# A hybrid decoder layer on eight cores: state products between the u blocks, and a static order made by a walk over four engine clocks

## The chip, the cores and the metric

The program runs on all 8 cores of one Trainium2 chip. The time is the device time of the slowest core in microseconds. Core pairs share a prompt sequence (each core computes the first half of it up to the state, and writes out its own half), and each core has 16 of the 128 sample rows. The cores exchange nothing; they share the HBM.

## The reference

One layer is computed for a prompt of 4 x 2048 tokens and for 128 sample rows, one token each. Cut to what matters:

```
h = rmsnorm(x); proj = h @ w_in            # q,k,v | gate | a,b | u
qkv = silu(causal_conv4(qkv)); q,k l2-normed
gated delta rule: prompt in 128-token chunks (triangular inverse by powers), state S per head
  sample rows:  S' = e^g S;  delta = (v - k^T S') * beta;  S = S' + k delta^T;  o = S^T q
o_a = rmsnorm(o) * silu(gate)
o_b = (trailing-window mean(u) - u) @ w_pool * scale        # windows 2, 4, 8, 16
x = x + rmsnorm(concat(o_a, o_b) @ w_out)
x = x + rmsnorm(square(relu(rmsnorm(x) @ w_up)) @ w_down)
outputs: y, new states, conv and pool tails
```

## The kernel before, in words

Activations lie with features on the 128 partitions; `hT` holds 16 feature blocks x 1040 tokens (1024 of the prompt half and 16 sample rows). Tokens are cut in three blocks of 347, 347 and 346 (`BLK`; smaller ones for the first half). Weights come in units of 128 x 4096 bf16 (1 MB) through four buffers `wbuf`, loaded by GpSimd's DMA queue; a unit is loaded when the one four before it is used up.

**Up to the output projection** three streams share the engines, and one list, `ORDER`, made at build time by `schedule()`, gives each engine its instructions in order: (1) the "F" stream, blocks of 16 matmuls (L737) in quarters, first the convolution blocks of the first half (0 to 83), then those of the core's own half and the gate blocks (84 to 143), then 24 u blocks with pooling products (L696) between them, and last, in the kernel before, the sample rows' work; (2) and (3) two "lanes", four heads each, which take 16 chunks of 128 tokens through some 25 to 29 TensorE steps each (L766 to L835; `P`, `Q`, `R` of the inverse are L835), with evictions on ScalarE (L1463, L1465) and VectorE (L1168) between them. An F block of the convolution is evicted by ScalarE (L1386), then three multiply-adds on VectorE (L999), a tanh on ScalarE (L1389) and a product on VectorE (L985), and stored by SyncE's queue.

The walk of the kernel before keeps one clock: `DEPS` has for each lane step the time after which its inputs are there, and a lane step is taken when that time is over, else a quarter of an F block.

**The two input norms** (8 groups of tokens each) lie in the same list: ScalarE squares (L1327), TensorE sums (L655), ScalarE takes Ln and Exp (L1339, L1341), and the product is made. For the first half VectorE makes it in 16 instructions (L958); for the second GpSimd multiplies first (L1653) and VectorE then (L962). Right behind each group TensorE has the a/b columns' product (L668, `ab`), which reads the normed group. Its first also waits for `w_c` at 32, which stands for two loads: `wab` and, behind the four weight units, `wpl`.

**The sample rows** follow the last u block: the states of four rows are loaded at a time, `r1` multiplies each of the 4 x 8 state matrices (f32) with two columns (L723), four times; `dl` and `fin` make delta and output; `os` (L726) sums squares.

**The output projection** is 48 groups of 16 matmuls (L869) in units of 256 columns, the three token blocks inside; each group has a sum of squares (L895). Then, for each block b: scale by the norm (L1228, `mid_scale`), add the residual on GpSimd (L1666), square on ScalarE (L1515), sum (L912), scale again into `hT` (L1238, `mid_h`). The MLP's first groups wait for `hT` of their block. VectorE's order there is scale 0, scale 1, h 0, scale 2, h 1, h 2. Then up and down groups of the MLP to the end.

Of the kernel before, what the change touches and what calls it, by code (L numbers as in the profile page):

```python
# [104 lines left out]
def frees(name):  # L105
    if name[0] in "PQR" and name[1:].isdigit():
# [19 lines left out]
def tables():  # L126
# [34 lines left out]
    def gate_units(hh):  # L161
        for u in H2:
            w = unit("in", base["gate"] + hh * 2 + u)
            for j in H2:
                for b in range(3):
                    block(w, "gate", 1, (hh * 2 + u) * 2 + j, j, b)

# [128 lines left out]
PET = {"ss": 0.5, "E": 1.1, "tr": 0.85}  # L296
DEPS = {
# [3 lines left out]
}  # L301
for _l in range(1, 6):
    DEPS["P%d" % _l] = (("Q%d" % (_l - 1), 1.0),)
    DEPS["Q%d" % _l] = (("P%d" % (_l - 1), 1.0),)
    DEPS["R%d" % _l] = (("P%d" % _l, 1.1), ("R%d" % (_l - 1), 1.2))


def schedule(fb, ntail, seq, need, gneed):
# [4 lines left out]
    end = [{}, {}]  # L313
# [1593 lines left out]
```

## Time and profile before

| | us |
|---|---|
| median of 3 runs | 2366.64 (2364.41 to 2393.77) |
| profiled execution | 2365.15 |
| its span, core 0 | 2363.5 (the eight cores: 2349.8 to 2363.5) |
| mean granted TensorE clock, core 0 | 0.915 |
| busy: TensorE, VectorE, ScalarE, GpSimd | 1914.0, 1115.8, 710.2, 595.5 |
| chain that ended last: TensorE, VectorE, issue, ScalarE, DMA | 62%, 16%, 9%, 6%, 4% |

The page's slices show TensorE at nine tenths or more from the MLP on, and between one and nine tenths before. What a change there is worth is read stage by stage: a row of windows gives busy time of each engine, the granted clock (1.00 is 2.4 GHz, 0.50 is 1.2 GHz) and DMA; a timeline row gives start, duration, what ran and, in brackets, how long its engine was idle before it and what ended that.

### The profile page before, as it was taken

To read this page: it belongs to the slowest core of one execution; us is meant where nothing else is said; L and a number is where in the kernel's file an instruction comes from. 1 tells how busy PE (TensorE), PEld (TensorE's weight loads), DVE (VectorE), ACT (ScalarE), POOL (GpSimd) and SP (SyncE) were. 2 spreads that over 40 slices of the span, in tenths; PEclk is the share of its full clock that TensorE was granted. 3 is DMA by queue.
4 is the path that set the end of the run, shared out by engine and by line. 5 is a ranking of instruction groups with operands and counts; after the bars stand their busy time and mean duration, and the time that the engine had idled before them with its cause. 6 is when DMAs were issued, how large, how long until landed. Compare 5 with 4: busy or idle time off the path is not lost.

```text
span 2363.5 us, 41575 instructions; the slowest of 8 cores (2349.8 to 2363.5 us)
## 1 busy us (share of the span) xinstructions
PE 1914.0 (81%) x14370; PEld 1282.7 (54%) x14370; DVE 1115.8 (47%) x2089; ACT 710.2 (30%) x1475; POOL 595.5 (25%) x660
## 2 busy tenths in 40 slices
PE   1665557788787778775979759999999999999994
PEld 1333335555555555443956436666666666666662
DVE  2555556677747775675110373333333323232357
ACT  1433455665445553443123322101001010101021
POOL 1003443644155535452100250202020202010011
PEclk9787779999999999997569879999999999999997
DMA  9224322113333233124213477454545454444636
GB/s 200 66 57 106 85 50 59 32 37 68 74 62 67 51 73 61 32 50 124 83 46 72 96 179 157 90 108 90 108 92 110 96 112 94 98 81 72 146 73 179
DMA packets 142264, 208.76 MB, mean 88 GB/s; under 512 B 47696, under 2 KB 122704, under 8 KB 127184
## 3 DMA queue, kind: packets, MB, share of 16 engines
q0 software_dynamic: 15584, 105.45, 25.2%
q1 hardware_dynamic: 126480, 100.65, 15.1%
q8 instruction: 125, 2.05, 0.4%
q14 instruction: 75, 0.61, 0.1%
HBM read 274.56 MB, written 38.27 MB: 132 GB/s over the span
## 4 chain that ended last, share of the span: by engine, by line
PE 62%; DVE 16%; issue 9%; ACT 6%; DMA 4%; POOL 2%; DVEq 1%; ACTq 0%; SPq 0%; POOLq 0%
PE pb L869 42%; PE pb L737 8%; PE pb L835 4%; DVE arena L999 4%; PE pb L723 2%; DMA wpl<-w_pool 2%; DVE arena L1168 2%; DVE arena L1228 1%; DVE arena L1292 1%; DVE arena L1017 1%; PE pb L771 1%; DVE hT L1238 1%; DVE hT L958 1%; DVE arena L985 1%; ACT arena L1389 1%
## 5 line engine op out<-in xcount | busy, mean ns | idle before, releaser
L869 PE MATMUL pb<-hT,wbuf 128*128 128x347 bf16 (+1 forms) x3840 | 577.3, 313 | 28.3 <-DVE hT L1238 26.9
L869 PEld LDWEIGHTS pb<-hT,wbuf 128*128 128x128 bf16 x3840 | 377.9, 98 | 224.5 <-issue 29.5
L869 PE MATMUL pb<-arena,wbuf 128*128 128x347 bf16 (+1 forms) x3072 | 468.3, 313 | 0.0
L869 PEld LDWEIGHTS pb<-arena,wbuf 128*128 128x128 bf16 x3072 | 300.3, 98 | 155.7
L737 PE MATMUL pb<-arena,wbuf 128*128 128x350 bf16 (+5 forms) x1920 | 336.4, 319 | 28.7 <-DVE arena L999 22.3
L1509 ACT ACTIVATE arena<-pb 128x347 bf16<-128x347 f32 (+1 forms) x192 | 88.2, 459 | 698.7 <-PE pb L869 698.7
L835 PE MATMUL pb<-arena 128*128 128x128 bf16 x2176 | 191.3, 231 | 107.9 <-DVE arena L1168 60.9
L1268 DVE TENSOR_TENSOR arena<-arena,pb 128x347 f32<-128x347 f32 (+1 forms) x336 | 172.3, 516 | 207.8 <-PE pb L869 207.8
L999 DVE SCALAR_TENSOR_TENSOR arena<-pb,pvh,arena 128x347 f32<-128x347 f32 (+3 forms) x360 | 205.2, 570 | 102.9 <-ACT arena L1386 83.1
L737 PEld LDWEIGHTS pb<-arena,wbuf 128*128 128x128 bf16 x1920 | 178.9, 99 | 121.7 <-issue 41.3
L835 PEld LDWEIGHTS pb<-arena 128*128 128x128 bf16 x2176 | 150.2, 104 | 169.3 <-issue 152.2
L1256 DVE TENSOR_TENSOR arena<-arena 128x347 bf16<-128x347 bf16 (+1 forms) x192 | 68.6, 363 | 356.1 <-ACT arena L1509 356.1
L1548 POOL DMA_DIRECT2D wbuf<-w_units x68 | 39.4, 580 | 669.3 <-PE pb L869 419.0
L1168 DVE TENSOR_TENSOR arena<-pb,arena 128x512 bf16<-128x512 f32 x192 | 131.7, 686 | 127.0 <-PE pb L835 121.6
L1463 ACT ACTIVATE arena<-pb 128x512 bf16<-128x512 f32 x192 | 114.7, 597 | 167.0 <-PE pb L835 165.7
L737 PE MATMUL pb<-hT,wbuf 128*128 128x344 bf16 (+1 forms) x768 | 154.7, 363 | 10.5 <-DVE arena L999 10.5
L985 DVE SCALAR_TENSOR_TENSOR arena<-arena 128x347 bf16<-128x347 f32 (+3 forms) x120 | 103.1, 859 | 121.9 <-ACT arena L1389 107.2
L1548 POOL DMA_DIRECT2D wbuf<-w_dunits x32 | 17.3, 540 | 402.6 <-PE pb L869 402.6
L737 PEld LDWEIGHTS pb<-hT,wbuf 128*128 128x128 bf16 x768 | 82.7, 112 | 61.8 <-issue 11.8
L1465 ACT ACTIVATE arena<-pb 128x512 bf16<-128x512 f32 x160 | 95.6, 598 | 37.8 <-PE pb L835 37.3
L1389 ACT ACTIVATE arena<-arena 128x347 f32<-128x347 f32 (+3 forms) x120 | 58.4, 487 | 115.5 <-DVE arena L999 115.1
L1386 ACT ACTIVATE arena<-pb,pvh 128x347 f32<-128x347 f32 (+3 forms) x120 | 64.6, 538 | 69.0 <-PE pb L737 69.0
(229 smaller groups left out, 1958.5 us busy)
## 6 DMA issues: line engine op xcount, KB each, us to landing
wbuf<-w_units POOLq DMA_DIRECT2D x68, 1024.0 KB, 8.4
wbuf<-w_dunits POOLq DMA_DIRECT2D x32, 1024.0 KB, 8.2
arena<-xm SPq DMA_DIRECT2D x8, 1040.0 KB, 5.6
arena<-xp SPq DMA_DIRECT2D x8, 1024.0 KB, 14.8
arena<-st_gdn SPq DMA_DIRECT2D x16, 512.0 KB, 4.2
o_gdn_s<-arena SPq DMA_DIRECT2D x16, 512.0 KB, 3.7
arena<-xr SPq DMA_DIRECT2D x16, 347.0 KB, 3.3
y_mid<-arena SPq DMA_DIRECT2D x2, 2776.0 KB, 16.4
```

Source lines behind the costliest of these rows:

```text
L737: ins = e.matmul(out=bk[:, 0:s["w"]], lhsT=wbuf[s["unit"] % 4][:, kc * 256 + s["j"] * 128:kc * 256 + (s["j"] + 1) * 128], rhs=src[:, kc, s ...
L835: ins = e.matmul(out=o4[h], lhsT=lt[:, h, :], rhs=rh[:, h, :], start=True, stop=True)
L869: ins = e.matmul(out=pb[b["pb"]][:, 0:n], lhsT=wbuf[s["unit"] % 4][:, kc * cols + s["j"] * 128:kc * cols + (s["j"] + 1) * 128], rhs=src[:, ...
L985: e.scalar_tensor_tensor(out=fo[cv % 2][:, 0:n], in0=th[v % 2][:, 0:n], scalar=1.0, in1=acc[v % 2][:, 0:n], op0=ALU.add, op1=ALU.mult).the ...
L999: e.scalar_tensor_tensor(out=acc[v % 2][:, 0:n], in0=bk[:, jj:jj + n], scalar=pvh[:, c:c + 1], in1=acc[v % 2][:, 0:n], op0=ALU.mult, op1=A ...
L1168: e.tensor_tensor(out=Tt[hh][1 - l % 2], in0=v4(t), in1=Tt[hh][l % 2], op=ALU.add).then_inc(gd[hh], 1)
L1256: e.tensor_tensor(out=uv, in0=uv, in1=uv, op=ALU.mult).then_inc(f_sq, 1)
L1268: e.tensor_tensor(out=dv, in0=dv, in1=pb[b["pb"]][:, 0:n], op=ALU.add).then_inc(f_dn, 1)
L1389: e.activation(out=th[v % 2][:, 0:n], in_=acc[v % 2][:, 0:n], func=AF.Tanh).then_inc(f_t, 1)
L1463: e.activation(out=Lm[hh][1 - int(nm[1]) % 2], in_=v4(t), func=AF.Copy).then_inc(ga[hh], 1)
L1465: e.activation(out=LTm[hh][1 - int(nm[1]) % 2], in_=v4(t), func=AF.Copy).then_inc(ga[hh], 1)
L1509: e.activation(out=blk(upT[s["G"] % 2], s["fc"], s["b"]), in_=pb[b["pb"]][:, 0:BLK[s["b"]][1]], func=AF.Relu).then_inc(f_re, 1)
```

## The change

It has five parts.

1. **The walk** keeps clocks for ScalarE, VectorE and GpSimd beside TensorE's (`free`), books every eviction on them with a cost of its own (`COST`), adds 0.2 for each hop between engines, and waits for banks (`frees`).
2. **The sample rows** move: `sn`, `gd`, `qk` between the last gate blocks, `r1` in 16 blocks of one row each between the u blocks (a state load of 512 KB each, two in flight, on SyncE's queue), `os` behind u block 21; only `sp` stays at the end.
3. **The input norms:** in the first, groups 3 to 7 get GpSimd's multiply by the norm and one VectorE instruction for the 16. The a/b products of the first half stand ahead of its block 14 (six) and 17 (two), those of the second half a group later. `wpl` and `brsT` are loaded at block 26, and the first a/b product waits for `wab` alone.
4. **The output projection:** its last four units run block by block, so that block 0 is complete after 32 groups of 48; its scale, residual and squares are put under the 16 groups left. VectorE's order becomes scale 0, h 0, scale 1, scale 2, h 1, h 2.
5. **Weight loads** of the first MLP units are placed between GpSimd's residual adds.

```
-    for kind, n in (("sp", 1), ("gd", 1), ("qk", 1), ("r1", 4), ("os", 1)):
-        for i in range(n):
-            block(None, kind, 1, i, 0, 0)
+    block(None, "sp", 1, 0, 0, 0)
...
+                if 1 <= nu <= 16:
+                    block(None, "r1", 1, nu - 1, 0, 0)
+                if nu == 20:
+                    block(None, "os", 1, 0, 0, 0)
...
-    for n8 in range(8):
-        w = unit("out", base["out"] + n8)
-        for j in H2:
-            for b in range(3):
...
+    for n8, j, b in ([(n8, j, b) for n8 in range(4) for j in H2 for b in range(3)] +
+                     [(n8, j, b) for b in range(3) for n8 in range(4, 8) for j in H2]):
...
+HOP = 0.2
+PET = {"ss": 0.5, "E": 1.3, "tr": 0.5}
+COST = {
+    "sqk": 1.06, "ssc": 0.16, "xe": 0.24, "ir": 1.04, "nk": 1.0, "al": 0.21, "aek": 0.21, "eq": 0.22, "DT": 0.6, "DA": 1.04, "DS": 1.2, "vb": 0.68, "km": 0.6,
...
+    def run(eng, dep, dur):
+        free[eng] = max(free[eng], dep + HOP) + dur
+        return free[eng]
...
+    def place(hh, it, t):
...
+        t += PET.get(nm, 0.43)
+        for eng, x in signals(ci, nm):
...
+            e_[ci, x] = run(eng, dep, COST.get(x, 0.6 if eng == "a" else 0.69))
+        return t
...
                 if half == 0 and c == 0:
-                    e.wait_ge(w_c, 32)
+                    e.wait_ge(w_c, 16)
...
-                        for tl in range(4):
-                            for h in range(8):
-                                n_ = tl * 8 + h
-                                ins = e.matmul(out=bk[:, n_ * 2:n_ * 2 + 2], lhsT=SS[i % 2][:, n_, :], rhs=kq2[:, h, i * 4 + tl, :], start=True, stop=True)
+                        for h in range(8):
+                            ins = e.matmul(out=bk[:, h * 2:h * 2 + 2], lhsT=SS[i % 2][:, h, :], rhs=kq2[:, h, i, :], start=True, stop=True)
...
+                elif half == 0:
+                    e.wait_ge(n_gx, i - 2)
+                    ins = e.tensor_tensor(out=hTp[:, :, 3 + 128 * g:131 + 128 * g], in0=xpb[g % 3],
+                                          in1=pvec[:, PV_PREMIX:PV_PREMIX + 16].unsqueeze(2).to_broadcast([128, 16, 128]), op=ALU.mult)
...
             mid_scale(0)
+            mid_h(0)
             mid_scale(1)
-            mid_h(0)
             mid_scale(2)
...
+                if b == 1 and f == 10:
+                    rsqrt(0, MS[0])
+                if b == 1 and f > 10:
+                    for p in ((0,), (1, 2), (3,), (4, 5), (6, 7))[f - 11]:
+                        x1_sq(0, p)
...
+                    if it[0] == "N" and g >= 3:
+                        e.wait_ge(n_rs, g + 1)
+                        e.tensor_tensor(out=xpb[g % 3], in0=xpb[g % 3], in1=nrs[g % 3][:, 0:128].unsqueeze(1).to_broadcast([128, 16, 128]),
+                                        op=ALU.mult).then_inc(n_gx, 1)
```

How the instructions move is seen on TensorE at three places. At the start (norm sums read `onesb`, a/b products `wab`, F blocks `wbuf`) the kernel before has

```order
L655 MATMUL pb<-arena,onesb 128x128 x48
L668 MATMUL pb<-wab,hT 128x16 x48
L737 MATMUL pb<-hT,wbuf 128x345 x48
L655 MATMUL pb<-arena,onesb 128x128 x16
L737 MATMUL pb<-hT,wbuf 128x345 x16
L668 MATMUL pb<-wab,hT 128x16 x16
L737 MATMUL pb<-hT,wbuf 128x345 x16
L655 MATMUL pb<-arena,onesb 128x128 x16
L737 MATMUL pb<-hT,wbuf 128x345 x16
L668 MATMUL pb<-wab,hT 128x16 x16
```

and the changed one, with its own line numbers,

```order
L762 MATMUL pb<-arena,onesb 128x128 x48
L843 MATMUL pb<-hT,wbuf 128x345 x48
L762 MATMUL pb<-arena,onesb 128x128 x16
L843 MATMUL pb<-hT,wbuf 128x345 x32
L762 MATMUL pb<-arena,onesb 128x128 x16
L843 MATMUL pb<-hT,wbuf 128x345 x32
L762 MATMUL pb<-arena,onesb 128x128 x16
L843 MATMUL pb<-hT,wbuf 128x345 x16
L843 MATMUL pb<-hT,wbuf 128x344 x48
```

The a/b product of three groups ahead of the first block, and each one behind a norm group, are gone from here.

In the second norm, one period from a/b product to a/b product stands before as

```order
L668 MATMUL pb<-wab,arena 128x16 x16
L737 MATMUL pb<-hT,wbuf 128x345 x4
L737 MATMUL pb<-hT,wbuf 128x344 x4
L785 MATMUL pb<-identb,arena 128x128 x4
L737 MATMUL pb<-hT,wbuf 128x344 x8
L835 MATMUL pb<-arena 128x128 x8
L655 MATMUL pb<-arena,onesb 128x130 x16
L737 MATMUL pb<-hT,wbuf 128x344 x8
L835 MATMUL pb<-arena 128x128 x12
L737 MATMUL pb<-hT,wbuf 128x344 x8
L835 MATMUL pb<-arena 128x128 x12
L668 MATMUL pb<-wab,arena 128x16 x16
```

and now as

```order
L774 MATMUL pb<-wab,arena 128x16 x16
L843 MATMUL pb<-hT,wbuf 128x344 x8
L843 MATMUL pb<-hT,wbuf 128x345 x12
L941 MATMUL pb<-arena 128x128 x8
L762 MATMUL pb<-arena,onesb 128x130 x16
L843 MATMUL pb<-hT,wbuf 128x345 x4
L843 MATMUL pb<-hT,wbuf 128x344 x8
L774 MATMUL pb<-wab,arena 128x16 x16
L843 MATMUL pb<-hT,wbuf 128x344 x8
L941 MATMUL pb<-arena 128x128 x12
```

There a norm sum was followed by 16 further F matmuls before the a/b product that needs it; now the a/b product between two norm sums is that of the group before, and fewer lane steps (rows without `wbuf`, `onesb`, `wab`) stand in the period.

The sample rows' state products (128x2) stand behind the last u block before,

```order
L835 MATMUL pb<-arena 128x128 x12
L800 MATMUL pb<-Sbf,arena 128x128 x4
L835 MATMUL pb<-arena 128x128 x8
L723 MATMUL pb<-arena 128x2 x32
L835 MATMUL pb<-arena 128x128 x8
L723 MATMUL pb<-arena 128x2 x32
L835 MATMUL pb<-arena 128x128 x4
L804 MATMUL pb<-arena 128x128 x4
L809 MATMUL pb<-arena 128x128 x4
L814 MATMUL pb<-arena 128x128 x4
```

and now between the u blocks (128x361, 128x362), the first of 16 here:

```order
L843 MATMUL pb<-arena,wbuf 128x362 x32
L924 MATMUL pb<-identb,arena 128x128 x4
L895 MATMUL pb<-arena 128x128 x4
L941 MATMUL pb<-arena 128x128 x4
L829 MATMUL pb<-brsT,hT 128x2 x8
L941 MATMUL pb<-arena 128x128 x8
L843 MATMUL pb<-arena,wbuf 128x361 x4
L941 MATMUL pb<-arena 128x128 x8
L899 MATMUL pb<-Sbf,arena 128x128 x4
L843 MATMUL pb<-arena,wbuf 128x361 x4
L941 MATMUL pb<-arena 128x128 x12
L843 MATMUL pb<-arena,wbuf 128x361 x4
```

Each group of 32 became four of 8, with lane steps and a u block between one and the next.

## Rows read from the trace of the kernel before

**Rows 1.** Windows by stage, core 0: PE, PEld, DVE, ACT, POOL busy, clock, DMA share, GB/s.
```profile
57.90:203.00 145.10, 88.87 (x596) 54.30 (x593) 73.40 (x180) 57.51 (x87) 3.67 (x5) 0.80 0.32 75
203.00:364.50 161.50, 86.87 (x767) 59.63 (x766) 86.56 (x108) 78.48 (x121) 66.29 (x44) 0.74 0.24 67
364.50:931.00 566.50, 455.20 (x4168) 307.18 (x4168) 386.23 (x712) 293.69 (x645) 261.28 (x325) 0.97 0.28 59
931.00:1092.00 161.00, 120.45 (x1036) 79.54 (x1035) 109.67 (x186) 70.68 (x171) 71.05 (x86) 0.93 0.20 38
1092.00:1214.40 122.40, 86.17 (x517) 75.90 (x515) 35.72 (x78) 25.68 (x66) 21.96 (x26) 0.55 0.37 103
1214.40:1338.00 123.60, 123.16 (x816) 80.62 (x816) 0.66 (x2) 38.98 (x97) 4.33 (x8) 0.98 0.36 69
1338.00:1411.00 73.00, 30.20 (x160) 16.15 (x160) 67.01 (x84) 25.24 (x42) 46.70 (x24) 0.67 0.67 175
```

**Rows 2.** Timeline of the start: start, duration, instruction [idle before <-releaser].
```profile
5.28 2.14 POOL L1548 DMA_DIRECT2D wbuf<-w_units  x4
...
24.48 8.49 DVE L958 SCALAR_TENSOR_TENSOR hT<-arena,pvec_sb 128x128 bf16<-128x128 f32 x32 [4.11 <-ACT arena L1341]
...
56.51 1.43 PE L668 MATMUL pb<-wab,hT 128*128 128x16 bf16 x48 [30.52 <-DMA wpl<-w_pool]
```

**Rows 3.** The weight buffers' view of the same start, its last line.
```profile
DMA to landing us min/median/max: 19.2/31.5/45.1
```

**Rows 4.** TensorE's waits, 57.9 to 364.5 us: in total, times, longest.
```profile
PE pb L668 <- DVE arena L962: 39.2, 8, 9.3
PE pb L668 <- DVE hT L958: 36.6, 5, 8.3
```

**Rows 5.** GpSimd's timeline: first and last of eight multiplies of the second norm.
```profile
201.46 4.21 POOL L1653 TENSOR_TENSOR arena<-arena 128x2080 f32<-128x2080 f32 x1 [7.35 <-ACT arena L1341]
...
345.42 4.22 POOL L1653 TENSOR_TENSOR arena<-arena 128x2080 f32<-128x2080 f32 x1 [7.44 <-ACT arena L1341]
```

**Rows 6.** Timeline of one period of the second norm, three of its engines.
```profile
217.01 1.10 PE L655 MATMUL pb<-arena,onesb 128*128 128x130 bf16 x16
...
220.48 4.22 POOL L1653 TENSOR_TENSOR arena<-arena 128x2080 f32<-128x2080 f32 x1
...
222.30 2.78 DVE L985 SCALAR_TENSOR_TENSOR arena<-arena 128x341 bf16<-128x341 f32 x1 [6.28 <-ACT arena L1389]
...
227.82 2.44 DVE L962 TENSOR_TENSOR arena<-arena,pvec_sb 128x2080 bf16<-128x2080 f32 x1
...
230.41 0.57 PE L668 MATMUL pb<-wab,arena 128*128 128x16 bf16 x16 [9.28 <-DVE arena L962]
```

**Rows 7.** TensorE's waits, 364.5 to 1092 us, the longest.
```profile
PE pb L835 <- DVE arena L1168: 41.7, 51, 4.0
```

**Rows 8.** TensorE's timeline from the last u block to the output projection.
```profile
1101.71 1.32 PE L696 MATMUL pb<-arena,wpl 128*128 128x347 bf16 x4 [9.49 <-DVE arena L1024]
...
1139.38 13.76 PE L723 MATMUL pb<-arena 128*128 128x2 f32 x64
...
1186.69 1.01 PE L835 MATMUL pb<-arena 128*128 128x128 bf16 x8
...
1196.57 0.27 PE L726 MATMUL pb<-sqs,onesb 128*128 128x128 bf16 x1 [2.69 <-DVE sqs L1108]
...
1214.39 1.90 PE L869 MATMUL pb<-hT,wbuf 128*128 128x347 bf16 x6 [1.43 <-DVE hT L1162]
```

**Rows 9.** Timeline between the output projection and the MLP, VectorE's.
```profile
1339.14 35.17 DVE L1228 SCALAR_TENSOR_TENSOR arena<-arena,pvec_sb,brsT 128x347 f32<-128x347 f32 x32 [0.42 <-ACT brsT L1494]
...
1376.01 8.02 DVE L1238 SCALAR_TENSOR_TENSOR hT<-arena,pvec_sb,brsT 128x347 bf16<-128x347 f32 x16 [1.27 <-ACT brsT L1494]
...
1396.45 14.33 DVE L1238 SCALAR_TENSOR_TENSOR hT<-arena,pvec_sb,brsT 128x347 bf16<-128x347 f32 x16 [1.27 <-ACT brsT L1494]
```

**Rows 10.** DMA issues, page part 6: the state loads of the later stage.
```profile
arena<-st_gdn SPq DMA_DIRECT2D x16, 512.0 KB, 4.2
```

More of the change, by code:

```diff
@@ L166, in gate_units @@
                     block(w, "gate", 1, (hh * 2 + u) * 2 + j, j, b)
+                    n += 1
+                    if hh and n == 5:
+                        block(None, "sn", 1, 0, 0, 0)
+                    if hh and n == 9:
+                        block(None, "gd", 1, 0, 0, 0)
+                        block(None, "qk", 1, 0, 0, 0)
     half_units(0, 0, "kv")
@@ L174, in tables @@
     pend = []
+    nu = 0
     for u in range(4):
@@ L237, in group @@
         return b
-    for n8 in range(8):
-        w = unit("out", base["out"] + n8)
-        for j in H2:
-            for b in range(3):
-                x = group(w, st="out", i=len(out))
-                out.append(dict(bank=x["idx"], unit=w, f=n8 * 2 + j, j=j, b=b, new=(j == 0 and b == 0)))
+    wo = [unit("out", base["out"] + n8) for n8 in range(8)]
+    for n8, j, b in ([(n8, j, b) for n8 in range(4) for j in H2 for b in range(3)] +
+                     [(n8, j, b) for b in range(3) for n8 in range(4, 8) for j in H2]):
+        x = group(wo[n8], st="out", i=len(out))
+        out.append(dict(bank=x["idx"], unit=wo[n8], f=n8 * 2 + j, j=j, b=b, new=(j == 0 and b == 0)))
     def ups(G):
@@ L383, in schedule @@
             order.append(("L", hh) + it)
-            if it[1] not in ("ld", "sq"):
-                t += PET.get(it[1], 0.43)
-            end[hh][it] = t
+            t = place(hh, it, t)
             ptr[hh] += 1
@@ L914, in mid_ss, with out_ss @@
                 ins.then_inc(z_ss, 1)
-            mid_ss(0)
+            def out_ss(b, f):
+                c0, n = BLK[b]
+                e.wait_ge(o_ev, 2 * (OI[f, b] + 1))
+                ins = e.matmul(out=pb[5 + b][:, 0:n], lhsT=onesb[:], rhs=osq[:, f, c0:c0 + n], start=(f == 0), stop=(f == 15))
+                if f == 15:
+                    ins.then_inc(o_ss, 1)
+            for s in OUT:
+                b, f = s["b"], s["f"]
+                ff(s, mixT, 16, 256)
+                if f < 8:
+                    if b == 2 and f >= 2:
+                        for x in range(3):
+                            out_ss(x, f - 2)
+                    continue
+                if b and f < 10:
+                    out_ss(b - 1, f + 6)
+                if f == 8:
+                    out_ss(b, 6)
+                elif f == 9:
+                    out_ss(b, 7)
+                else:
+                    out_ss(b, f - 2)
+                if (b, f) == (2, 9):
+                    mid_ss(0)
+            out_ss(2, 14)
+            out_ss(2, 15)
             for i, s in enumerate(UP[:24]):
@@ L1089, in sample @@
                 elif nm == "qkm":
-                    e.wait_ge(f_mm, max(s["k"] for s in FB if s["kind"] == "pool" and s["ch"] < 6) + 1)
                     w("qsc")
@@ L1656, in _ @@
             nfirst = UP[0]["unit"] + 4
-            for i in range(NIN + 4, nfirst):
+            for i in range(NIN + 4, NIN + 8):
                 load(i)
@@ L1662, in _ @@
                     q = b * 8 + p
+                    for j, at_q in enumerate(UPL):
+                        if at_q == q:
+                            load(NIN + 8 + j)
                     fv = ffa[:, 2 * p:2 * p + 2, c0:c0 + n]
```

316 lines of the change are left out of this document (201 added, 115 removed), and 5 rows, old and new, of tables (COST, DEPS).

## The prediction

> **What bounds the kernel now.** I read the windows by stage first, since an edit is worth what its own stage gives [rows 1]. In the output projection TensorE is busy for 123.16 of 123.6 us, and the page's slices show the same for the MLP: nothing there can be won, and the change only reorders the one. Ahead of it TensorE is busy for 88.87 of 145.1 us in the first half's blocks up to 23, 86.87 of 161.5 in the second norm, 455.20 of 566.5 in the lanes' main part, 120.45 of 161 in the u blocks, 86.17 of 122.4 in the tail, and 30.20 of 73 between projection and MLP. VectorE is nowhere full except in that last one (67.01 of 73). So the upper part is bound by the order in which one engine waits for another, and each wait must be named.
>
> The timeline of the start shows TensorE idle for 30.52 us until `wpl` has landed, with VectorE done with three groups at 24.48 + 8.49 = 33.0 [rows 2]. TensorE's waits then give 39.2 us in 8 waits and 36.6 us in 5 for the a/b products (L668) [rows 4]. In the tail the clock is 0.55 and the four state products take 13.76 us each [rows 1, 8].
>
> **Start.** The first a/b product no longer stands before block 0, so block 0 waits for three groups (33.0) and weight unit 0. The four units land 19.2 to 45.1 us after issues from 5.28 on [rows 2, 3]; the first to land is there at 24.5, the median one at about 37. I take 33.0, as unit 0 is issued first: TensorE starts 56.5 - 33.0 = 23 us earlier. Units 1 to 3 are needed by blocks 2, 4 and 6, and the last is there at about 52, when block 6 is due. Bounds: 19 (the median landing) and 24.
>
> **First norm.** Groups 3 to 7 no longer stop TensorE at their a/b product: 36.6 us of waits go at most. But the path to `hT` gets a GpSimd multiply. Its like on 2080 columns takes 4.21 us [rows 5], and the VectorE instruction behind it 2.44 where 16 took 8.49 / 2 = 4.25 a group [rows 2, 6]. The next things late are VectorE's own: a product L985 took 2.78 us, not its half, while GpSimd multiplied [rows 6], so VectorE saves 4.25 - 2.44 = 1.8 and loses about 2.3 a group. No F block waits for these groups before block 8. I leave 1.7 us a group of the 7.3 saved: 5 x 5.6 = -28. Bounds 0 and -36.6.
> Of the port the Trainium skill (SBUF — State Buffer, the part on the shared port pair) says that a VectorE instruction with two SBUF inputs and a GpSimd one that reads SBUF exclude each other for the whole instruction; the 2.78 us row agrees. Taken at its worst, VectorE would stand 4.2 us a group, not 2.3, and the term would be -18.
>
> **Second norm.** Eight multiplies start at 201.46 to 345.42, so a period is 143.96 / 7 = 20.57 us [rows 5]. In the one shown the sum starts at 217.01, GpSimd ends at 224.7, VectorE starts its part at 227.82, and the a/b product starts at 230.41: 13.4 us, and the next square waits for the block behind [rows 6]. Now TensorE goes on with the next F block at once. What then sets the period is the loop over the other engines: sum 1.1, Ln and Exp with their function tables to 220.5 (3.5 from the start), GpSimd 4.2 (7.7), VectorE 2.4 (10.1), and some 3 for the block's product and the next square: 13 us, and 14 with the few lane steps left. 8 x 6.6 gives -53, and with the edge of the last group -55. Bounds: -39.2 (only the waits go) and -61 (13 us).
> The price: by the order, lane 0 was near the end of its third chunk at block 39, and now is near the end of its first. Two chunks fall into the next stage.
>
> **Lanes.** Two chunks more. TensorE is busy 455 us in this stage [rows 1] for some 22 chunks beside 104 blocks of 2.4 (a projection group of 2.6 without its sum of squares); that makes about 9 us of TensorE a chunk, and at the stage's 80% 10 to 11 of time: +21. Against it stands the new walk. TensorE waited 41.7 us in 51 waits for VectorE's L1168 alone, the most of any [rows 7], and 455.20 of 566.5 leaves 111 us idle. A walk that books VectorE's time should not put a lane step where its eviction queues; I take a fifth of the idle time, -21. Sum 0. Bounds -60 (half of the idle time, less the chunks) and +50.
>
> **U blocks.** They take in 16 state products. A group of 32 (two passes each, 64 records) took 13.76 us at the clock 0.50 [rows 1, 8], thus 3.44 a row, and 1.7 at 1.00. TensorE's clock was 0.93 among the u blocks [rows 1], so 16 x 1.7 = 27. The stage has 161 - 120.45 = 40.5 us idle, and a product waits for nothing but a load issued two products (some 15 us) before; loads of 512 KB landed in 4.2 us later on [rows 10]. SyncE's queue holds only lane loads behind it. I let half of the 27 hide, and add 2 for the small sample instructions: +15. Bounds 0 and +57 (3.44 a row, none hidden, 2 more).
>
> **Tail.** 122.4 us before. Left are: the wait for the last pooling input, 9.49 [rows 8]; the six pooling products and `sp`, about 5; the lane from the end of chunk 14, about 7.5, its transposes and first products of chunk 15, about 4; and from P0 of chunk 15 at 1186.69 to the projection at 1214.39, 27.7, less about 3 for `os` (2.69 us of wait) [rows 8]. Sum 50.7, with a chip of `sp`'s wait 52: -70. Bounds -60 and -80.
>
> **Between projection and MLP.** A group takes 123.6 / 48 = 2.6 us. Block 0's sums are complete 14 groups, 36 us, before the end (call it zero). One group later the scale starts: 35.17 / 2 = 17.6 us for 16 [rows 9], then the last add and square, 24; the sum of block 0 stands behind group 42 (at 21), so TensorE waits 3 and takes 2.5. The projection ends at 42.5. `hT` of block 0 took 8.02 us [rows 9] and is ready at 39, so the MLP starts at once, where TensorE was busy for only 30.20 of 73 us [rows 1]. But scale 1 now follows h 0: 41 to 59, scale 2 to 67 or 75, h 1 (14.33 with GpSimd beside it [rows 9]) to 82 or 90. Block 0 of the MLP is done at 64 to 71, so about 15 us idle come back there. Block 1 starts at 86; before it started 73 us behind the end of the projection [rows 1], at 36 + 73 = 109. That is -23. Bounds -10 and -30.
>
> **Sum.** -23 - 28 - 55 + 0 + 15 - 70 - 23 = -184. From the profiled execution's 2365.15 that is 2181, and I say **2180**; the median of 2366.64 is 1.5 above that execution, well inside what a measurement can tell. About 2% (47 us) is what separates a change from none.
>
> **The rivals.**
> (a) **Forecast**, 0.55: 2130 to 2230.
> (b) **The walk is better than I allow**, 0.13: the lanes gain 60 and the u blocks hide all products: 2181 - 60 - 15 = 2106, say 2110. For it: every engine had slack in the lanes. Against: any list in fixed order waits where one duration differs from its table.
> (c) **The clock falls among the u blocks**, 0.10. During the state products TensorE was busy for 14 of 14 us at 0.50 [rows 1], so these matmuls alone did not bring the clock back. If spreading them holds it at 0.50, the stage's 120.45 us at 0.93 become 224, with 55 of products 279, against my 176: +100, 2280. Against: the u blocks alone ran at 0.93 with a quarter of their time idle, and their long matmuls now stand between the products.
> The Trainium skill (TensorE: Matmul & The Clock Gate, the part on oscillation) has thin matmuls with pauses between them fall back again and again to the slow level; by it this rival is the one to fear.
> (d) **The order is worse in the lanes**, 0.15: the three streams packed closer, idle time up by 40% (45 us) instead of down: 2181 + 66 = 2247.
> (e) **State loads late**, 0.04: three us a product, 48: 2229.
> (f) **Slower than before**, 0.03: the walk takes lane steps too early by its hop of 0.2. The place is each lane step on TensorE from the first chunk to the last, 2 lanes x (8 x 25 + 8 x 29) = 864 of them, and everything behind one in its queue stands. Now the largest kind waits 41.7 / 51 = 0.8 us where it waits. From 184 / 864 = 0.21 us more a step the gain is gone; at 0.35 it costs 302: 2483. Against: evictions have a cost in the new table, and the old one used like sums.
> That the change does not do what it says I exclude: the order shows the moves.
>
> The range takes (a), most of (b) and (d), (e), and the near side of (c): **2110 to 2270**. Faster by over 2%: 0.93; within 2%, 0.04, mainly (d) and (c) together; slower 0.03.
>
> **What would show it.** The first F block at 33 (not 56.5). GpSimd's multiplies of the second norm 13 to 14 us apart. Lanes from the last multiply to the first u block about as long as before. State products of 1.7 us (3.4 would be (c)) and a u stage of some 176 us. 52 us from its end to the projection. The MLP's first group right behind the projection, then a gap of 15 us before its block 1. The forecast is wrong if the multiplies stay 20 us apart, or if TensorE's waits in the lanes grow.

## The result and the profile after

The changed kernel takes **2229.67 us** (median of 4, 2228.55 to 2231.74) against 2366.13 for the kernel before beside it: a ratio of 0.9399, 95% interval 0.933 to 0.9467 (the ratio is of means, in which the kernel before has one execution of 2393.77; the two medians give 0.942). In some executions of any of these kernels one die shows a lower granted clock and takes longer; the ratios and rows in this text leave such dies and executions out. The forecast was 2180 with a range of 2110 to 2270. The time is 50 us above the forecast, inside the range, and at the very edge of the case that I called likeliest (2130 to 2230).

The profiled execution took 2229.26 us, its span 2227.7 on core 3; before it was 2365.15 and 2363.5 on core 0. The spans differ by 135.8. The table cuts both at the first eviction of a block, which lies a few us from the window edges of [rows 1]; each column adds up to the span within 0.2 us. The last four columns are the experiments below; each is of the slowest core of its profile, and E2's of core 7.

| stage (us) | before | after | after − before | E1 old walk | E2 walk alone | E3 a/b back | E4 square early |
|---|---|---|---|---|---|---|---|
| to block 0 | 62.7 | 37.5 | −25.2 | 37.8 | 63.1 | 37.8 | 38.9 |
| blocks 0 to 23 (first norm) | 140.4 | 126.3 | −14.1 | 122.1 | 142.3 | 136.9 | 123.6 |
| blocks 24 to 38 (second norm) | 161.5 | 111.0 | −50.5 | 124.2 | 150.4 | 143.0 | 90.9 |
| block 39 to the u blocks (lanes) | 569.2 | 599.3 | +30.1 | 597.0 | 587.5 | 600.6 | 595.8 |
| u blocks | 159.2 | 180.2 | +21.0 | 222.4 | 127.8 | 179.2 | 180.2 |
| tail, to the projection | 126.4 | 55.2 | −71.2 | 24.9 | 155.7 | 54.7 | 55.1 |
| projection, to block 1 of the MLP | 199.9 | 165.8 | −34.1 | 171.2 | 197.7 | 167.9 | 174.5 |
| rest of the MLP | 944.3 | 952.4 | +8.1 | 961.0 | 944.7 | 960.5 | 948.0 |
| span | 2363.5 | 2227.7 | −135.8 | 2260.6 | 2369.4 | 2280.6 | 2206.8 |

Two single cores differ by chance as well: within the one execution of the changed kernel the lanes take 589.6 to 599.3 us, the rest of the MLP 946.7 to 958.1. So the same cuts were made on all eight cores, and these are the differences of their medians:

| stage (us) | after − before | E1 − after | E3 − after | E4 − after |
|---|---|---|---|---|
| to block 0 | −24.5 | +1.3 | +1.6 | +1.8 |
| first norm | −16.7 | +2.6 | +12.8 | −1.7 |
| second norm | −50.0 | +12.4 | +31.2 | −20.3 |
| lanes | +31.5 | +5.0 | +1.2 | −1.9 |
| u blocks | +22.7 | +34.8 | −0.5 | −1.0 |
| tail | −71.9 | −30.0 | 0.0 | −0.1 |
| projection, to block 1 | −32.9 | +2.7 | +0.6 | +0.1 |
| rest of the MLP | +8.9 | +3.0 | +3.5 | +1.1 |

The windows by stage of the changed kernel, core 3, with the columns of [rows 1] (stretch, its length, then busy time of PE, PEld, DVE, ACT, POOL, granted clock, DMA share, GB/s):

```profile
0.00:32.80 32.80, 5.63 (x49) 4.95 (x50) 15.58 (x57) 9.03 (x11) 6.11 (x29) 1.00 0.93 209
32.80:163.00 130.20, 88.26 (x639) 55.21 (x640) 63.68 (x105) 56.45 (x86) 26.13 (x12) 0.83 0.47 107
163.00:274.00 111.00, 67.34 (x563) 46.52 (x561) 71.56 (x79) 56.24 (x79) 48.93 (x27) 0.78 0.43 108
274.00:582.00 308.00, 245.90 (x2300) 165.08 (x2300) 212.50 (x401) 175.66 (x358) 135.16 (x167) 0.94 0.25 51
582.00:874.00 292.00, 245.90 (x2097) 162.57 (x2098) 190.64 (x355) 138.32 (x334) 139.98 (x177) 0.95 0.33 68
874.00:1055.00 181.00, 154.35 (x1335) 110.74 (x1333) 111.28 (x219) 75.52 (x180) 75.58 (x90) 0.92 0.35 83
1055.00:1107.00 52.00, 25.60 (x200) 17.37 (x201) 22.00 (x43) 19.33 (x52) 15.84 (x19) 0.59 0.19 47
```

Three things are to be seen against [rows 1]. In the second norm TensorE is busy for 67.34 of 111 us where it was 86.87 of 161.5: less work in the stage, since lane steps moved out of it, and fewer waits. In the lanes it is busy for 245.90 + 245.90 = 491.8 us where it was 455.20, 36.6 more. And the tail, where the clock was lowest (0.55), has 25.60 us of TensorE in it instead of 86.17.

TensorE's waits of the changed kernel, for the two norms (32 to 274 us), then for the lanes (274 to 874): who waits for whom, us in total, times, the longest.

```profile
PE pb L762 <- ACT arena L1449: 61.9, 13, 7.8
PE pb L843 <- DVE arena L1121: 14.4, 6, 7.5
...
PE pb L843 <- DVE arena L1121: 29.5, 27, 5.0
PE pb L872 <- POOL arena L1708: 21.3, 7, 8.7
PE pb L891 <- DVE arena L1260: 16.7, 13, 2.2
```

The 39.2 and 36.6 us for the a/b products of [rows 4] are gone. In their place TensorE now waits for the norm's square (L1449 on ScalarE), in 13 waits of up to 7.8 us, in front of the sum of squares (L762); 41.4 us in 7 of them lie in the second norm and 20.5 in 6 in the first. L1121 is VectorE's convolution step.

### The profile page after: what moved, and what is told of

It is laid out like the page before. It is cut to its first block, busy times and chain, and to the rows that moved or that the text cites. A ratio compares the mean times of both kernels' runs of the same rounds, so it can differ in the third digit from the quotient of the medians.

```text
span 2227.7 us, 41589 instructions; the slowest of 8 cores (2215.1 to 2227.7 us)
## 1 busy us (share of the span) xinstructions
PE 1898.8 (85%) x14370; PEld 1260.4 (57%) x14370; DVE 1089.8 (49%) x2026; ACT 705.8 (32%) x1477; POOL 606.1 (27%) x665
## 4 chain that ended last, share of the span: by engine, by line
PE 61%; DVE 12%; issue 9%; ACT 7%; DMA 5%; POOL 4%; DVEq 0%; SPq 0%; ACTq 0%; POOLq 0%
PE pb L975 43%; PE pb L843 8%; PE pb L941 5%; DVE arena L1121 4%; DMA arena<-xr 2%; DVE arena L1414 1%; DMA sc_kT<-arena 1%; DVE arena L1139 1%; DVE arena L1107 1%; PE pb L877 1%; ACT arena L1449 1%; PE pb L829 1%; DMA arena<-xp 1%; DVE arena L1353 1%; ACT arena L1511 1%
## 5 line engine op out<-in xcount | busy, mean ns | idle before, releaser
L975 PEld LDWEIGHTS pb<-hT,wbuf 128*128 128x128 bf16 x3840 | 377.9, 98 | 199.9 <-issue 4.7
L843 PE MATMUL pb<-arena,wbuf 128*128 128x350 bf16 (+5 forms) x1920 | 345.6, 325 | 37.7 <-DVE arena L1121 27.1
L843 PEld LDWEIGHTS pb<-arena,wbuf 128*128 128x128 bf16 x1920 | 181.5, 101 | 137.6 <-issue 53.5
L1121 DVE SCALAR_TENSOR_TENSOR arena<-pb,pvh,arena 128x347 f32<-128x347 f32 (+3 forms) x360 | 205.4, 571 | 67.2 <-ACT arena L1508 45.6
L941 PE MATMUL pb<-arena 128*128 128x128 bf16 x2176 | 186.7, 226 | 48.3 <-DVE arena L1291 13.9
L941 PEld LDWEIGHTS pb<-arena 128*128 128x128 bf16 x2176 | 142.2, 101 | 110.7 <-issue 95.2
L843 PE MATMUL pb<-hT,wbuf 128*128 128x344 bf16 (+1 forms) x768 | 148.4, 356 | 30.9 <-DVE arena L1121 16.8
L1291 DVE TENSOR_TENSOR arena<-pb,arena 128x512 bf16<-128x512 f32 x192 | 130.7, 687 | 87.7 <-PE pb L941 83.5
L1107 DVE SCALAR_TENSOR_TENSOR arena<-arena 128x347 bf16<-128x347 f32 (+3 forms) x120 | 101.6, 847 | 83.0 <-ACT arena L1511 63.2
L843 PEld LDWEIGHTS pb<-hT,wbuf 128*128 128x128 bf16 x768 | 82.6, 111 | 85.1 <-issue 34.7
L762 PE MATMUL pb<-arena,onesb 128*128 128x128 bf16 (+1 forms) x256 | 26.3, 284 | 82.0 <-ACT arena L1449 73.5
```

The lines of the kernel that those rows point to most:

```text
L843: ins = e.matmul(out=bk[:, 0:s["w"]], lhsT=wbuf[s["unit"] % 4][:, kc * 256 + s["j"] * 128:kc * 256 + (s["j"] + 1) * 128], rhs=src[:, kc, s ...
L941: ins = e.matmul(out=o4[h], lhsT=lt[:, h, :], rhs=rh[:, h, :], start=True, stop=True)
L975: ins = e.matmul(out=pb[b["pb"]][:, 0:n], lhsT=wbuf[s["unit"] % 4][:, kc * cols + s["j"] * 128:kc * cols + (s["j"] + 1) * 128], rhs=src[:, ...
L1107: e.scalar_tensor_tensor(out=fo[cv % 2][:, 0:n], in0=th[v % 2][:, 0:n], scalar=1.0, in1=acc[v % 2][:, 0:n], op0=ALU.add, op1=ALU.mult).the ...
L1121: e.scalar_tensor_tensor(out=acc[v % 2][:, 0:n], in0=bk[:, jj:jj + n], scalar=pvh[:, c:c + 1], in1=acc[v % 2][:, 0:n], op0=ALU.mult, op1=A ...
L1291: e.tensor_tensor(out=Tt[hh][1 - l % 2], in0=v4(t), in1=Tt[hh][l % 2], op=ALU.add).then_inc(gd[hh], 1)
```

## Why the second norm came out and the first did not

GpSimd's multiplies of the second norm, the first and the last of eight:

```profile
162.29 4.22 POOL L1796 TENSOR_TENSOR arena<-arena 128x2080 f32<-128x2080 f32 x1 [3.63 <-ACT arena L1463]
...
266.44 4.23 POOL L1796 TENSOR_TENSOR arena<-arena 128x2080 f32<-128x2080 f32 x1 [10.53 <-ACT arena L1463]
```

The period is (266.44 − 162.29) / 7 = 14.9 us, where it was 20.57 [rows 5] and 13 to 14 was forecast. What sets it is seen in ScalarE's timeline of one period (start, duration, instruction, and in brackets the idle time ahead of it and who ended it):

```profile
205.73 1.28 ACT L1461 ACT_TABLE_LOAD   x1 [1.30 <-PE pb L762]
207.02 0.37 ACT L1461 ACTIVATE arena<-pb,epst 128x130 f32<-128x130 f32 x1
...
214.48 0.49 ACT L1511 ACTIVATE arena<-arena 128x342 f32<-128x342 f32 x1 [4.45 <-DVE arena L1121]
...
216.26 1.95 ACT L1449 ACTIVATE arena<-arena 128x2080 bf16<-128x2080 f32 x1
220.49 1.28 ACT L1461 ACT_TABLE_LOAD   x1 [2.28 <-PE pb L762]
```

The next square (216.26) stands on ScalarE behind the tanh of a block (214.48), which waited 4.45 us for VectorE. TensorE meanwhile stands 5.96 us in front of the sum, at 218.46. So the loop that is left is square, sum, root; it runs through the block's own chain of copy, convolution and tanh. And it runs through GpSimd's multiply too, though the block's product and convolution do not read its result. In the period after this one:

```profile
222.70 4.23 POOL L1796 TENSOR_TENSOR arena<-arena 128x2080 f32<-128x2080 f32 x1 [10.53 <-ACT arena L1463]
...
227.22 1.92 DVE L1121 SCALAR_TENSOR_TENSOR arena<-pb,pvh,arena 128x341 f32<-128x341 f32 x3
```

The root is followed by the multiply (222.70 to 226.93). VectorE's product L1107 of the block (224.53, shown in the last section) takes 2.77 us in place of 0.50 and ends at 227.30; the convolution stands behind it (227.22 to 229.14), then the tanh (229.23), the square (231.01), the sum (233.21), and the next root's table load at 235.24, which is 14.75 after the one at 220.49. So 2.3 us of the period are that product. The forecast's loop had GpSimd, VectorE and "some 3 for the block's product and the next square"; how these hang together it left open, and the period came out 0.9 above its upper 14.

The first norm has two blocks in such a loop, and the same link between them. ScalarE's timeline over one group, and VectorE's:

```profile
46.81 1.28 ACT L1461 ACT_TABLE_LOAD   x1
...
51.42 1.28 ACT L1511 ACT_TABLE_LOAD   x1 [2.11 <-DVE arena L1121]
...
53.11 1.89 ACT L1449 ACTIVATE arena<-arena 128x2048 bf16<-128x2048 f32 x1
...
58.29 0.49 ACT L1511 ACTIVATE arena<-arena 128x342 f32<-128x342 f32 x1 [2.85 <-DVE arena L1121]
58.79 1.28 ACT L1461 ACT_TABLE_LOAD   x1
```

```profile
53.63 2.29 DVE L1080 TENSOR_TENSOR hT<-arena,pvec_sb 128x2048 bf16<-128x2048 f32 x1 [2.29 <-POOL arena L1792]
...
56.27 1.93 DVE L1121 SCALAR_TENSOR_TENSOR arena<-pb,pvh,arena 128x342 f32<-128x342 f32 x3
```

From one table load for the root to the next is 58.79 − 46.81 = 12.0 us. In it ScalarE idles for 2.11 + 2.85 = 4.96, both times for a convolution of VectorE. The second of these (56.27) stands in VectorE's queue behind the scaling L1080, which itself waited 2.29 us for GpSimd's multiply and held whatever was behind it. The forecast had looked at GpSimd and VectorE alone; it neither counted ScalarE's two function-table loads of 1.28 a group nor asked what was queued behind the instruction that waits for GpSimd. It allowed 1.7 us a group; its own figures for VectorE, a loss of 2.3 against a saving of 1.8, do not give that number.

## The experiments

Each was timed against the kernel before on one chip, in three rounds.

**E1, the old walk in the changed kernel.** Everything else of the change stays (a/b products later, state products among the u blocks, the new order between projection and MLP). The edit puts the table of fixed latencies back in place of the engine clocks:

```
     def ready(hh):
         ci, nm = seq[ptr[hh]]
-        if nm in ("ld", "sq"): return 0.0
-        ... (engine clocks)
+        r = 0.0
+        for dep, lat in DEPS.get(nm, ()):
+            r = max(r, end[hh].get((ci, dep), 0.0) + lat)
+        if nm in ("KS", "QS") and ci:
+            r = max(r, end[hh].get((ci - 1, "KV"), 0.0) + 2.2)
+        return r
     def fready():
+        return 0.0
```

> The changed kernel with the order made by the walk of the kernel before (one clock, the old table of lags); the placing of sample rows, norms and projection stays. Theory A, the new walk is worth about nothing: what it saved in the second norm by holding lane steps back it paid in the lanes, as chunks that moved. Then the time is 2215 to 2245, GpSimd's multiplies of the second norm lie 17 us or more apart and the stretch from the last of them to the first gate block is 20 us or more shorter than the changed kernel's 308. Theory B, the walk is a part of the gain: 2260 or more, longer in the lanes and the u blocks alike.

Measured: 2262.2 us, ratio 0.9543 (0.9519 to 0.9568). The changed kernel's ratio is 0.9399 (0.933 to 0.9467); the walk is worth about 33 us in this company. That is the time of the second expectation (2260 or more); the multiplies stand 16.7 us apart, (275.34 − 158.34) / 7, just under the 17 of the first. By the slowest cores none of it is in the lanes (597.0 against 599.3) and the first norm is 4.2 worse with the new walk; the medians of eight cores do not bear either out. By them the new walk gives 12.4 us in the second norm, 5.0 in the lanes, 4.8 in u blocks and tail together, 2.6 in the first norm, and 7.0 in what is left. The windows of E1, core 7, second norm, two of lanes, u blocks:

```profile
159.90:284.10 124.20, 80.99 (x716) 57.33 (x715) 84.76 (x101) 71.23 (x107) 67.23 (x45) 0.81 0.38 99
284.10:582.60 298.50, 230.64 (x2146) 156.48 (x2145) 201.49 (x379) 164.11 (x331) 121.17 (x151) 0.94 0.24 51
582.60:881.10 298.50, 239.15 (x2098) 160.04 (x2097) 187.32 (x355) 139.46 (x335) 139.91 (x177) 0.97 0.32 66
881.10:1103.50 222.40, 176.17 (x1478) 126.68 (x1476) 123.41 (x244) 88.00 (x208) 88.49 (x104) 0.84 0.28 67
```

Read with the number of instructions, the lanes tell more than their length. The old walk ran 716 matmul records in the second norm and 2146 + 2098 = 4244 in the lanes; the new one 563 and 2300 + 2097 = 4397. So the new walk leaves 153 records out of the norm, does them in the lanes, and needs hardly longer there: TensorE is busy for 469.79 of 597.0 us (0.787) with the old walk, for 491.8 of 600.0 (0.820) with the new one; on the other cores the two shares are within 0.005 of these. And E1's waits in the lanes (the same view as above) have at their head

```profile
PE pb L961 <- DVE arena L1311: 40.5, 36, 6.2
PE pb L863 <- DVE arena L1141: 26.2, 29, 4.0
```

where L1311 is the lane step that is L1291 in the changed kernel and L1168 in the one before ([rows 7]: 41.7 in 51, the u blocks included; 34.3 in 42 in the lanes alone). With the new walk this kind is 3.3 us in 4. The waits that I expected the walk to remove are removed; that the stage is hardly shorter is the work that it takes in. In the u blocks the granted clock is lower with the old walk: 0.84 on this core and 0.84 to 0.90 on the eight, against 0.87 to 0.92 with the new one. A part of what the new walk gives there is clock, and no run separates it from the order.

**E2, the new walk alone.** The kernel before with the new walk's clocks, its blocks, products and queues as they were (costs for the products in their old form: one allowance of 9.0 us a product of four rows in place of 1.8 a row).

```
-PET = {"ss": 0.5, "E": 1.1, "tr": 0.85} ... DEPS = {...}
+HOP = 0.2 ... COST = {...}; AFTER = {...}; USES = {...}
     norm_at[25 + 2 * g, 3] = [("NM", g, 2), ("AB", 1, g)]     (as before)
```

> The kernel before with the new walk alone; norms, a/b products, sample rows and projection as before. Theory A, the walk is worth about nothing: 2345 to 2390 beside 2366. Theory B, the walk is a part of the gain by itself: 2330 or less, with TensorE's waits in the lanes below the 149 us of the kernel before.

Measured: ratio 1.0 (0.9988 to 1.0013). Alone the walk is worth nothing, to 3 us. Yet the parts moved (core 7): second norm 161.5 to 150.4, lanes 569.2 to 587.5, u blocks 159.2 to 127.8, tail 126.4 to 155.7. What it takes from one stage it pays in the next. TensorE's share in the lanes rises here too (482.1 of 587.6, 0.820, where it was 0.804), and in the lanes the waits of TensorE for L1168 fall from 34.3 us in 42 to 3.6 in 5, while those for the convolution grow from 22.3 to 32.9. E2 with E1 shows that the walk's 33 us are had only together with the other parts; it can't be given a term of its own in a sum. Which part makes the room (the a/b product off TensorE's path, or the state products out of the tail) no run separates.

**E3, the a/b products back where they were.** Everything else as in the changed kernel.

```
-        norm_at[25 + 2 * g, 3] = [("NM", g, 2)]
-        if g: norm_at[25 + 2 * g, 2] = [("AB", 1, g - 1)]
+        norm_at[25 + 2 * g, 3] = [("NM", g, 2), ("AB", 1, g)]
-    pre[4] = [("N", 3, 2), ("N", 4, 0)]
+    pre[4] = [("N", 3, 2), ("N", 4, 0), ("AB", 0, 3)]
     ... (and so for groups 0 to 2 ahead of block 0, and 4 to 7)
```

> The changed kernel with the a/b products at their old places, behind the norm group they read, in both norms; the first still waits for its own small load alone. Theory A, these products stood in TensorE's way, and moving them gave the 50 us of the second norm and the 14 of the first: 2230 plus 50 to 65, thus 2280 to 2295, with multiplies 20 us apart. Theory B, the second norm got shorter because fewer lane steps stand in it: 2235 to 2250, multiplies 15 to 17 us apart. The start stays at 33 us in both.

Measured: ratio 0.9656 with a wide interval (0.9484 to 0.9827), since it rests on three executions, of 2280.19, 2282.16 and 2298.9. The ratio alone proves little; the profile decides here. TensorE's waits of 37 to 318 us:

```profile
PE pb L771 <- DVE arena L1081: 73.4, 8, 10.9
PE pb L771 <- DVE hT L1077: 37.1, 5, 8.7
```

The five waits of 36.6 us in the first norm are back (37.1 in 5), and the eight of the second are 73.4 where they were 39.2 [rows 4]. The first norm's stage is 10.6 longer and the second's 32.0; the start is 37.8 against 37.5 although three a/b products stand ahead of block 0 again. So of the start's −25 us the moved product earns at most 1.6 here (the medians): it is the wait for `wpl` that went [rows 2], and this wait is away in E3 as well. The multiplies stand 18.9 us apart, (305.58 − 173.20) / 7, near the 20 of the first expectation; the second (2235 to 2250, and 15 to 17 apart) is out. But the first asked for 50 and 14 us in the two norms, and they gave 32 and 11: in the second norm E3 is still 18.5 below the kernel before, with 550 matmul records in the stage where there were 767. In the first norm, taking away 37 us of waits gave 10.6. Between E3 and the changed kernel the waits for the square grow there from 6.1 us in 3 to 20.5 in 6, those for the convolution from 10.9 in 4 to 14.4 in 6, and one of 7.0 for the scaling L1080 is new. That is the missed step of the first norm, undone and measured.

**E4, the square earlier.** The issue of the square and sum for the next group is moved ahead on ScalarE and TensorE, and in the first norm the square too gets a place of its own between two quarters of a block.

```
-        norm_at[24 + 2 * g, 1] = [("NM", g, 0)]
+        if g == 0:
+            norm_at[24, 1] = [("NM", 0, 0)]
...
+        norm_at[25 + 2 * g, 2] = ... + ([("NM", g + 1, 0)] if g < 7 else [])
-    pre[4] = [("N", 3, 2), ("N", 4, 0)]
+    pre[4] = [("N", 3, 2)];  norm_at[3, 2] = [("N", 4, 0)]
```

> The changed kernel with ScalarE's square of each norm group ahead of the tanh of the block in front, thus in the time in which ScalarE waits for VectorE. Theory A, the norms' loop runs through ScalarE's order (square, sum, Ln and Exp, then tanh behind VectorE's three multiply-adds), and the square leaves it: 5 groups by 2 us and 8 groups by 4 us, 2180 to 2200. Theory B, the loop is set by GpSimd's multiply and what VectorE holds behind it: the squares run earlier but the multiplies stay 14.5 us or more apart, and the time is 2220 to 2232.

Measured: 2207.48 us (fastest 2204.54), ratio 0.9306 (0.9279 to 0.9333), the best kernel of this study. Against the changed kernel's ratio that is 0.0093, or 22 us, and the spans say 20.9; the two intervals overlap between 0.933 and 0.9333, the times themselves (2204.54 to 2208.31 and 2228.55 to 2231.74) do not. It lies between the two expectations, 2180 to 2200 and 2220 to 2232: the loop through ScalarE's order is borne out in the second norm, with 20 us of the 32 that were expected, and the second expectation in the first norm. The second norm is 20.1 us shorter and shows why:

```profile
160.97 4.22 POOL L1799 TENSOR_TENSOR arena<-arena 128x2080 f32<-128x2080 f32 x1 [2.94 <-ACT arena L1466]
...
246.45 4.23 POOL L1799 TENSOR_TENSOR arena<-arena 128x2080 f32<-128x2080 f32 x1 [7.39 <-ACT arena L1466]
```

(246.45 − 160.97) / 7 = 12.2 us a period instead of 14.9, and the waits for the square in the stage fell from 41.4 us in 7 to 17.9 in 5. The lanes are not longer for it (−3.5, −1.9 by the medians), so this was not paid there. The 8.7 us that the table shows lost up to block 1 of the MLP, and the 4.4 gained behind, are of the single core: six of E4's eight cores take 165.7 to 166.3 us up to block 1, and the medians differ by 0.1 and 1.1. In the first norm E4 gains 2.7 us (1.7 by the medians) and no period: two multiplies of GpSimd still stand 12.0 apart (48.65 and 60.65), with ScalarE

```profile
48.84 1.90 ACT L1452 ACTIVATE arena<-arena 128x2048 bf16<-128x2048 f32 x1
...
57.94 0.49 ACT L1514 ACTIVATE arena<-arena 128x342 f32<-128x342 f32 x1 [4.67 <-DVE arena L1124]
58.44 1.28 ACT L1464 ACT_TABLE_LOAD   x1
```

Counted from the root's table load of the same group (46.44 here, 46.81 in the changed kernel), the square starts 2.4 us behind it instead of 6.3, ScalarE then waits longer for the convolution (0.32 and 4.67 where it was 2.11 and 2.85), and the next root's load comes 12.0 us behind the first in both. So in the first norm the square does not bind: TensorE waited for it because it was the last to come, and something else comes last when it is gone. The link that remains in both traces is the convolution behind `hT`'s scaling on VectorE, behind GpSimd. That this detour is what costs is argued from the timelines, not shown: the kernel with VectorE scaling alone, which would show it, was not run.

## Why the prediction held, and where its steps missed

**Start, −23, measured −25.2.** TensorE's first F block starts at 32.77 where 33.0 was forecast; three groups on VectorE set it, and no weight unit. E3 adds that the moved a/b products have next to no share in it.

**First norm, −28, measured −14.1: missed.** The step that failed is "I leave 1.7 us a group of the 7.3 saved", a loss counted only on VectorE. The loop of a group closes over ScalarE (two table loads, tanh, square) and over the convolution queued behind the scaling that waits for GpSimd. It takes 12.0 and 11.3 us. TensorE's waits in the stage were 36.6 us for the a/b products, 10.5 for the convolution, 5.8 for the square and 3.3 for one other, 56.2 in all; now they are 20.5 for the square, 14.4 for the convolution and 7.0 for a scaling, 41.9. So 36.6 went and 22 came back elsewhere. The bounds (0 and −36.6) held it, and the −18 that the forecast gives as its worst case was nearer than its −28.

**Second norm, −55, measured −50.5.** That the a/b product stood in TensorE's way, and that a loop over the other engines then sets the period, is as forecast. E3 gives +32.0 for the a/b products alone, and E1 another 13 for the walk. The period is 14.9 against 14. What the forecast did not have is the order of the loop: the square behind the tanh, which E4 takes out for another 20.1, and the product held beside GpSimd's multiply.

**Lanes, 0, measured +30.1: missed.** Forecast: +21 for two chunks moved in, −21 for the walk. The chunks moved as forecast: 4397 matmul records against 4168 are 229 more, two chunks' worth. But TensorE is busy for 36.6 us more, not 18. The larger part of the difference is not the price of the work, it is the clock. 455.20 us at 0.97 are 441.5 us of full clock, 491.8 at 0.945 (the mean of 0.94 and 0.95) are 464.8: 23 us of work and 13 of lower clock. These windows differ a little from the stage; cut at the evictions on all eight cores, and with each busy stretch taken at its own clock, the work is 443.2 and 463.9 in the median (no core is more than 1.3 from it). That is 20.7 us of work, near the 18, in 33.9 us of busy time, so 13 us are the lower clock again. At the stage's share of 0.804 before, 33.9 us are 42 of time. Against that stands the better use, 0.820 for 0.804: 491.8 / 0.804 − 600 = 12 us. So 42 − 12 = 30 where 21 − 21 was forecast. The step that failed is "at the stage's 80% 10 to 11 of time": it priced the chunks at the old clock, and the sum has no term for a lower one, which cost 13 us of busy time, 16 of the stage. The walk's −21 is near by itself: against E1's share, 0.787, it is 491.8 / 0.787 − 600 = 25 us, and the waits for L1168 went (E1 has them). But with the old walk the rest of the change brings the share down from 0.804 to 0.787, about 13 us, and for that the sum had no term either. TensorE's idle time is 108 us where it was 111; another wait of VectorE, L843 for L1121 (29.5 in 27), and one of GpSimd (21.3 in 7) head the list now. Why the clock is lower stays open: it was 0.97 to 0.99 on the eight cores before, and it is 0.94 to 0.96 here, 0.95 to 0.96 in E1 and 0.95 to 0.97 in E2, so it came down with the walk alone and with the rest alone.

**U blocks, +15, measured +21.0.** The products are

```profile
L829 PE MATMUL pb<-brsT,hT x256: 168/251/352, 876.9 to 1018.3; 128*128 128x2 f32 x128
...
876.94 1.90 PE L829 MATMUL pb<-brsT,hT 128*128 128x2 f32 x16
```

(the first row: shortest, median and longest of 256 matmuls in ns, first and last start; the second: one product in TensorE's timeline). Fifteen of the sixteen products take 1.84 to 1.92 us, not 1.7, at a granted clock of 0.98 to 1.00; the last one takes 3.52 at 0.50. That is 32 for sixteen, and about a third of it hid. Half of 32 in place of half of 27 accounts for 2.5 us of the 6 that the step was too kind, the share that hid for the rest. No wait for a state load stands in TensorE's list of the stage, so rival (e) did not come. Rival (c) came for that one product alone:

```profile
1013.07 0.38 PE L941 MATMUL pb<-arena 128*128 128x128 bf16 x4 [2.70 <-DVE arena L1291]
1014.32 1.01 PE L941 MATMUL pb<-arena 128*128 128x128 bf16 x8 [0.87 <-ACT arena L1587]
1015.13 3.52 PE L829 MATMUL pb<-brsT,hT 128*128 128x2 f32 x16
```

The stage's clock came down a little, to 0.92 where it was 0.93 (0.87 to 0.92 on the eight cores, 0.92 to 0.95 before). By the Trainium skill (TensorE: Matmul & The Clock Gate, the part on oscillation) thin matmuls with pauses between them fall back to the slow level again and again. Here they stand between long ones, and the trace shows little of it: 0.98 to 1.00 under fifteen of them. With the old walk's order around the same sixteen products (E1) the stage had 0.84, so the order bears on it.

**Tail, −70, measured −71.2.** From the last u eviction to the projection's first matmul (1104.98) it is 51 us where 50.7 to 52 were worked out. The wait for the last pooling input is 6.86 instead of 9.49 [rows 8]. The number is partly luck: the forecast gives the walk no part in this term, and the walk moved 30.3 us into the tail and 42.2 out of the u blocks in the changed kernel (30.0 and 34.8 by the medians). Tail and u blocks together, −55 forecast and −50.2 measured, are the fairer reading.

**Between projection and MLP, −23, measured −26.0** (−34.1 up to block 1, +8.1 behind it). Scale 1 behind `hT` of block 0 and scale 2 ahead of `hT` of block 1 stand as forecast:

```profile
1220.77 7.94 DVE L1363 SCALAR_TENSOR_TENSOR hT<-arena,pvec_sb,brsT 128x347 bf16<-128x347 f32 x16 [3.69 <-ACT brsT L1616]
...
1245.53 13.03 DVE L1353 SCALAR_TENSOR_TENSOR arena<-arena,pvec_sb,brsT 128x346 f32<-128x346 f32 x16 [1.27 <-ACT brsT L1616]
...
1260.26 7.95 DVE L1363 SCALAR_TENSOR_TENSOR hT<-arena,pvec_sb,brsT 128x347 bf16<-128x347 f32 x16 [1.27 <-ACT brsT L1616]
```

Scales 1 and 2 took 13 us each and not 17.6, and `hT` of block 1 took 7.95 where I allowed 14.33 with GpSimd beside it. In exchange the sum for block 1 stood in the middle of TensorE's first MLP groups and stopped it for 4.67 us at once and 9.8 in 5 waits. The forecast let TensorE idle some 15 us in front of block 1, and put nothing behind it. In front the waits came to 11.2 (with 1.4 for `hT`), so block 1 started earlier than forecast, −34.1 for −23; behind it the sum for block 2 stopped TensorE for another 5.7 us in 4 waits, and the clock there was 0.94 for 80 us where it was 1.00. That is most of the +8.1. The two stages have to be read together.

**The sum.** Measured by stage: −25.2 − 14.1 − 50.5 + 30.1 + 21.0 − 71.2 − 26.0 = −135.9, against −184. The 48 us between are 30 of the lanes and 14 of the first norm, with 6 of the u blocks and 4.5 of the second norm against 6 of three others. Rival (d), a worse order in the lanes with 45 us more of idle time, is wrong in its mechanism though its number (2247) was near: idle time was 108 us for 111, and the clock was lower.

**What stays open.** Parts 2, 4 and 5 of the change (sample rows, order of the projection, places of the weight loads) were not undone one by one; their terms rest on the stages before and after. Beyond that: whether the GpSimd detour costs or saves in the first norm (argued above), why the granted clock in the lanes is lower, which part leaves the walk its room, how the cost grows with the number of state products (doubling them was not tried), and whether the walk's allowance of 0.2 us a hop is best. The rest of the MLP takes between 944.3 and 961.0 us in six kernels that all share its code, and 946.7 to 958.1 on the cores of one of them; so no claim of less than 10 us on one stage of one core is to be trusted without the other cores.

## To carry to other kernels

An instruction that waits for another engine holds everything queued behind it. Before a wait is booked as gain, list for each engine what stands behind the new wait and follow the loop of one period through all engines, ScalarE's table loads among them. Work that is moved out of a bound stage has to be priced in its new one by records times their duration there, at the share of that stage, and with a bound for a lower clock: here the work was priced nearly right and the clock took another 13 us. Compare stages on all cores before a difference of a few us is given a reason. And the walk, better on paper, was worth 0 alone here and 33 us in company: give such a part no term of its own, but one together with the others.

## What was not expected of the hardware

- VectorE's product L1107 takes 0.50 us by itself and 2.36 and 2.77 when it starts beside GpSimd's 4.2 us multiply (the last of the three ends at 227.30, the multiply beside it at 226.93). The Trainium skill (SBUF — State Buffer, the part on the shared port pair) has such pairs exclude each other; the trace agrees:

```profile
210.19 2.36 DVE L1107 SCALAR_TENSOR_TENSOR arena<-arena 128x341 bf16<-128x341 f32 x1 [5.08 <-DMA sc_kT<-arena]
217.14 0.50 DVE L1107 SCALAR_TENSOR_TENSOR arena<-arena 128x342 bf16<-128x342 f32 x1
224.53 2.77 DVE L1107 SCALAR_TENSOR_TENSOR arena<-arena 128x341 bf16<-128x341 f32 x1 [5.05 <-ACT arena L1511]
```

- The price of the thin f32 matmuls of the state products does not quite follow the clock. Before, 64 records took 13.76 us at the clock 0.50 ([rows 8]), thus 3.44 for 16 of them; here 16 take 3.52 at 0.50 but 1.84 to 1.92 at 0.98 to 1.00, where half of 3.44 would be 1.72. A price read at the low clock and halved was 0.2 us a product too low.
